# Two head norms moved into the attention units, two down-projection slabs rounded one stage earlier, and three norms of 256 tokens computed token by token

**Profiler page.** How to read it: one execution, slowest core, us unless ns; L and a number is a source line. 1 busy time by engine, 2 the same in 40 slices (tenths; PEclk the granted TensorE clock), 3 DMA queues, 4 the chain that set the end, 5 groups by cost and what they waited for, 6 DMA issues and landing times.

```text
span 2646.0 us, 39338 instructions
## 1 busy us (share of the span) xinstructions
PE 2490.5 (94%) x15336; PEld 2167.7 (82%) x15336; DVE 1215.7 (46%) x2576; ACT 1128.6 (43%) x2371; POOL 1493.4 (56%) x1318
## 2 busy tenths in 40 slices
PE   7889999998899999999999999989989999888998
PEld 6679997885588888888878787888868888888998
DVE  3545502236737888774242112122364888743211
ACT  2345534115526786773032002042364667544532
POOL 1018775770354554544975788764234666666876
PEclk9999999999999999999989999989999999999999
DMA  7566453237622212214323323333544322264554
GB/s 204 173 182 176 135 133 119 88 94 241 195 88 72 72 56 64 80 47 151 101 69 96 96 96 95 89 102 96 160 148 120 88 80 80 80 175 135 184 159 112
DMA packets 388966, 312.98 MB, mean 118 GB/s; under 512 B 12576, under 2 KB 374082, under 8 KB 387778
## 3 DMA queue, kind: packets, MB, share of 16 engines
q1 hardware_dynamic: 385874, 297.75, 38.1%
q10 hardware_dynamic: 2352, 12.59, 1.2%
q0 software_dynamic: 576, 0.43, 0.2%
HBM read 303.40 MB, written 7.34 MB: 117 GB/s over the span
## 4 chain that ended last, share of the span: by engine, by line
PE 72%; DVE 9%; POOL 8%; issue 5%; ACT 2%; DMA 2%; POOLq 1%; SPq 0%; DVEq 0%; ACTq 0%
PE PS L696 36%; PE PS L1077 9%; POOL rounded L2642 8%; PE PS L754 4%; PE PS L1084 3%; PE PS L719 3%; DVE mid_a L2385 2%; PE PS L1205 2%; PE PS L1118 2%; PE PS L654 2%; PE PS L1127 2%; PE PS L996 1%; PE PS L1008 1%; PE PS L908 1%; DVE mid_v L2439 1%
## 5 line engine op out<-in xcount | busy, mean ns | idle before, releaser
L2642 POOL TENSOR_TENSOR rounded<-ring,rounded 128x512 fp32r<-128x512 f32 (+1 forms) x872 | 1112.1, 1308 | 784.0 <-ACT rounded L1330 452.7
L696 PE MATMUL PS<-rounded 128*128 128x256 f32 (+1 forms) x6864 | 1150.4, 330 | 28.6 <-DVE rounded L2579 8.1
L696 PEld LDWEIGHTS PS<-rounded 128*128 128x128 f32 x6864 | 1028.8, 192 | 146.1 <-issue 16.5
L2665 POOL TENSOR_TENSOR rounded<-ring,constants 128x512 fp32r<-128x512 f32 x216 | 229.4, 1093 | 273.9 <-PE PS L696 141.7
L1077 PE MATMUL PS<-rounded 128*128 128x512 f32 (+1 forms) x1536 | 346.5, 382 | 12.7 <-POOLq L2612 7.6
L1077 PEld LDWEIGHTS PS<-rounded 128*128 128x128 f32 x1536 | 277.7, 190 | 68.2 <-POOLq L2612 7.9
L1330 ACT ACTIVATE rounded<-ring 128x2048 fp32r<-128x2048 f32 (+1 forms) x99 | 179.8, 1822 | 162.2 <-DMA ring<-in_w_mlp_dram 59.5
L2385 DVE SCALAR_TENSOR_TENSOR mid_a<-PS,V,mid_a 128x510 f32<-128x510 f32 (+3 forms) x256 | 182.1, 714 | 28.2 <-ACT mid_a L1657 20.7
L1695 ACT ACTIVATE rounded<-constants,mid_v 128x128 fp32r<-128x128 f32 x384 | 150.0, 391 | 0.0
L1695 ACT ACTIVATE rounded<-constants,big 128x128 fp32r<-128x128 f32 x384 | 150.0, 391 | 0.0
L1084 PE MATMUL PS<-rounded 128*128 128x256 f32 x1152 | 147.7, 286 | 0.0
(11 more groups left out here) (263 smaller groups left out, 3042.4 us busy)
## 6 DMA issues: line engine op xcount, KB each, us to landing
ring<-in_w_mlp_dram SPq DMA_DIRECT2D x64, 1024.0 KB, 5.6
ring<-in_w_in_dram SPq DMA_DIRECT2D x56, 1024.0 KB, 5.4
ring<-in_ada_w_dram SPq DMA_DIRECT2D x48, 1024.0 KB, 5.3
ring<-in_w_in_dram SPq DMA_DIRECT2D x81, 512.0 KB, 4.1
ring<-in_w_up_dram SPq DMA_DIRECT2D x44, 512.0 KB, 5.1
ring<-in_w_ssd_o_dram SPq DMA_DIRECT2D x16, 1024.0 KB, 5.7
ring<-in_w_out_dram SPq DMA_DIRECT2D x12, 1024.0 KB, 5.2
ring<-in_w_down_dram SPq DMA_DIRECT2D x16, 704.0 KB, 4.8
```

Of the source, the lines that this page charges most:

```text
L696: mm = pe.matmul(PS[:, b, 0:cols], w[:, k, m * P:(m + 1) * P], x(half * kt + k), start=(half == 0 and k == 0 and n_pass == 0), stop=(half ...
L2642: ins = pool.tensor_tensor(lo[:, r], raw[:, r], hi[:, r], ALU.subtract)
L2665: ins = pool.tensor_tensor(hi[:, r], raw[:, r], ones[:, 0:1].broadcast_to([P, 512]), ALU.mult)
```

**Timings so far.**

| what | value |
|---|---|
| time, median of 3 runs | 2650.56 us (2649.21 to 2650.8) |
| profiled execution: time, span | 2647.76 us, 2646.0 us |
| busy PE / DVE / ACT / POOL | 94% / 46% / 43% / 56% |
| chain that ended last: PE / DVE / POOL / issue | 72% / 9% / 8% / 5% |
| norms of 256 tokens, all in the chain | 3 (L1303 at 190.6, 2431.5 and 2635.4 us) |

**Task.**

```python
def rms_norm(x, g):
    xf = x.astype(jnp.float32)
    y = xf * lax.rsqrt(jnp.mean(xf * xf, axis=-1, keepdims=True) + NORM_EPS)
    return (y * g.astype(jnp.float32)).astype(x.dtype)
...
        qa = apply_axial_rope(rms_norm(qa, qa_norm_g), tables)
        ka = apply_axial_rope(rms_norm(ka, ka_norm_g), tables)
        out_a = global_gqa_attention(qa, ka, va)
        out_b = dilated_mixture_attention(rms_norm(qb, qb_norm_g), rms_norm(kb, kb_norm_g), vb)
        mixed = jnp.concatenate([rms_norm(out_a, outa_norm_g), rms_norm(out_b, outb_norm_g)], axis=-1)
        x = x + mixed @ w_out
        x = x + conv_ffn(rms_norm(x, norm2_g), w_up, conv_w, conv_b, w_down)
...
def conv_ffn(h, w_up, conv_w, conv_b, w_down):
    u = h @ w_up
    ...
    gate, val = u[..., :D_FF], u[..., D_FF:]
    return (jax.nn.gelu(gate) * val) @ w_down
...
        xl = xl + mod_l[5] * sq_relu_mlp(modulate(xl, norm_mlp_g[l], mod_l[3], mod_l[4]), w_mlp1[l], w_mlp2[l])
...
    return rmsnorm(xl, final_norm_g)
```

**Patch.** Head tiles 12 and 13 are left out of the norms ahead of the units and are normed one at a time by DVE in rounds 3 and 5 of the loop over the units; `sq1` moves so that the units' buffers do not overwrite it. The first two down slabs are rounded by ACT within the last two of the 22 up tiles, between the convolution's middle tap and the gelu; the order of the down slabs' buffers changes with it. The norms of 256 tokens (`norm2_g`, the second layer's `norm_mlp_g_2`, the final one) take the form that those of 512 tokens had.

```diff
-        sq1 = view(big2, 0, 14, SEQ)
+        sq1 = view(big2, 18 * SEQ, 14, SEQ)
...
-        down_at = slabs_at("mid_a", "mid_o")
+        down_at = [AT["mid_o"] + SLAB, AT["mid_a"], AT["mid_a"] + SLAB, AT["mid_o"]]
...
             def mean_square(k, sq, cols):
 
                 pe.wait_ge(*c.need(squares))
-                if cols == T:
-                    mm = sums_by_token(k, sq, k == 0)
-                else:
-                    mm = pe.matmul(PS[:, 4, 0:cols], ones, sq[:, k, 0:cols], start=(k == 0), stop=(k == KT - 1))
+                mm = sums_by_token(k, sq, k == 0, cols // P)
                 if k == KT - 1:
                     mm.then_inc(*c.made(mean_sq))
-                    if cols == T:
-                        spread_rms()
+                    spread_rms(cols // P)
...
             def root(cols):
 
                 act.wait_ge(*c.need(mean_sq))
-                ms, to = (PS[:, 4, 0:TT], stat[:, 204:204 + TT]) if cols == T else (PS[:, 4, 0:cols], PS[:, 4, 0:cols])
-                act.activation(to, ms, ACT.Sqrt, scale=1.0 / D, bias=eps[:, 0:1]).then_inc(*c.made(rms_ready))
+                n = cols // P
+                act.activation(stat[:, 204:204 + n], PS[:, 4, 0:n], ACT.Sqrt, scale=1.0 / D, bias=eps[:, 0:1]).then_inc(*c.made(rms_ready))
...
                 round_slab(ups, 3 + j, up_at)
+                if j >= FFT - 2:
+                    round_slab(downs, j - (FFT - 2), down_at, down_words)
                 act.wait_ge(*c.need(taps_done))
...
-            for n in range(len(downs)):
+            for n in range(2, len(downs)):
                 round_slab(downs, n, down_at, down_words)
...
                 dve.wait_ge(*c.need(rms_ready))
                 rstd = PS[:, 4, :]
-                if cols == T:
-                    step(dve.reciprocal(stat[:, 208:208 + TT], stat[:, 204:204 + TT]))
...
-                else:
-                    step(dve.reciprocal(rstd[:, 0:cols], rstd[:, 0:cols]))
-                    settle()
+                n = cols // P
+                step(dve.reciprocal(stat[:, 208:208 + n], stat[:, 204:204 + n]))
+                settle()
+                for t in range(n):
+                    dve.tensor_scalar(y_diag[:, t, :], ident, stat[:, 208 + t:209 + t], None, ALU.mult)\
+                        .then_inc(*c.made(rms_diag))
+                dve.wait_ge(*c.need(rms_spread))
...
-            for n in range(3, 7):
+            for n in range(3, 6):
                 norm_heads(n)
+
+            def norm_head(j):
+                if j % 2 == 0:
+                    dve.wait_ge(*c.need(head_rms))
+                step(dve.reciprocal(sq1[:, j, :], sq1[:, j, :]))
+                settle()
+                dve.scalar_tensor_tensor(out=raw1[:, j, :], in0=raw1[:, j, :], scalar=col(gains[j]), in1=sq1[:, j, :],
+                                         op0=ALU.mult, op1=ALU.mult).then_inc(*c.made(head_normed))
...
                     weights1(u - 1)
                     settle()
                     settle(a_ready)
+                if u in (3, 5):
+                    norm_head(12 + (u - 3) // 2)
```

More of the change, by code:

```diff
@@ L768, in mean_square, with sums_by_token, spread_rms @@
                 pe.wait_ge(*c.need(squares))
-                if cols == T:
-                    mm = sums_by_token(k, sq, k == 0)
-                else:
-                    mm = pe.matmul(PS[:, 4, 0:cols], ones, sq[:, k, 0:cols], start=(k == 0), stop=(k == KT - 1))
+                mm = sums_by_token(k, sq, k == 0, cols // P)
                 if k == KT - 1:
                     mm.then_inc(*c.made(mean_sq))
-                    if cols == T:
-                        spread_rms()
-            def sums_by_token(k, sq, first):
-                for t in range(TT):
+                    spread_rms(cols // P)
+            def sums_by_token(k, sq, first, n_tok=TT):
+                for t in range(n_tok):
                     mm = pe.matmul(PS[:, 4, t:t + 1], sq[:, k, t * P:(t + 1) * P], ones[:, 0:1], start=first and t == 0,
-                                   stop=(k == KT - 1 and t == TT - 1))
+                                   stop=(k == KT - 1 and t == n_tok - 1))
                 return mm
-            def spread_rms():
-                for t in range(TT):
+            def spread_rms(n_tok=TT):
+                for t in range(n_tok):
                     pe.wait_ge(*c.need(rms_diag))
@@ L1489, in taps @@
                 act.activation(PS[:, (tile0 + 2 * j) % 4, 0:SEQ], cv1[:, j % 2, 0, :], ACT.Gelu_apprx_tanh).then_inc(*c.made(gate_act))
+            down_words = FFT // 2 * P
             for j in range(FFT):
                 taps(j)
-            down_words = FFT // 2 * P
             tile[0] += 2 * FFT
             c.skip(dve_freed, 2 * FFT)
-            for n in range(len(downs)):
+            for n in range(2, len(downs)):
                 round_slab(downs, n, down_at, down_words)
```

**After the run.** The edit hardly moved the run time (-0.45%).

The change made the kernel faster, by nearly twice what was forecast (6.8 us): 2638.05 us (median of 5 runs, 2630.67 to 2639.48) against 2650.14 us (2649.21 to 2650.8), a ratio of 0.9955 with a 95% interval of 0.9943 to 0.9967. The profiled execution took 2639.16 us.

The account below looks back on a forecast made before the run. TensorE was taken as the bound almost everywhere, waiting in short gaps for other engines; 3.4 + 2.1 + 1.2 - 0.7 = 6.0 us, plus half of up to 1.5 us for slow matmuls, gave 2643.8 us, range 2640.5 to 2647.8.

Parts of the forecast that it names:

- First units: Wait ahead of the first units: with the last head pair's norm gone, DVE's first maximum can begin 3.4 us earlier.
- the head norms done later: Two late head norms, about 2.2 us of DVE each, fall into A units with some 2 us slack; nothing counted back.
- The slow matmuls behind that wait: PE's first matmuls after the units' wait ran at half pace; a shorter wait may spare up to 1.5 us, half counted.
- Up to down: Start of the down stage: first slab rounded one tile earlier, so PE waits for DVE alone; gain 2.1 us.
- The way to the other side: Late head norms and roundings stall PE 2 us in each of four places, down stage's gain lost: 2653 us; slower 0.04.
- The norms: Three norms of 256 tokens: small steps and half the spread replace the reciprocal; 0.4 us each, 1.2 us, less 0.7.
- dearer sums: First norm of 256 tokens: seven sums inside the matmul stream cost about 0.1 us more each, 0.7 us back.

**Why the prediction was wrong.**

The change shortened the waits of TensorE that were forecast, and the two larger of them gave what was forecast. The prediction fell short by what it said of the norms of 256 tokens: their part gave 5.2 us where 0.5 was counted.

- **First units: right.** Forecast 3.4 us from norming the last pair of heads later, so that DVE takes the first units' maximum earlier. The trace shows 3.45, and with the two late head norms alone the kernel took 2645.98 us against 2649.77. That the head norms done later cost nothing was right as well: the units behind are no longer than before.
- **The slow matmuls behind that wait: half counted, by luck near.** The up to 1.5 us were counted half. The stretch from there to the output projection took 51.6 us before, 50.1 in two of the three traces with the late head norms and 51.6 in the third.
- **Up to down: right.** Forecast 2.1 us from rounding two down slabs a stage earlier. PE started 2.30 us earlier, released by DVE, and with the slabs alone the kernel took 3.0 us less (0.5 to 5.3 by the interval).
- **The way to the other side did not come.** Stalls of 2 us in four places were priced with the down stage's gain lost; each of the three parts alone made the kernel faster. Added up, that way gives about 2654 us and not 2653, on which nothing hangs.
- **The norms: the step that failed.** The sum was 0.4 us for each of three norms less 0.7 for dearer sums in the matmul stream. The dearer sums cost 0.02 us each and not 0.1, and the chain behind the first norm's sums became 0.8 us shorter and not 0.4, as the spread (the matmuls that bring the norm back to all rows) took 0.72 us where half of the 512-token spread, 1.05, had been reckoned. The second norm gave 0.2 to 0.7 us (the stretch of PE around it took 28.15 us before and 27.5 to 27.9 with the token form) and the last 0.3 to 0.8 (4.07 us from the last update of the activations to the norm's products before, 3.28 to 3.79 with the token form). So in the two traces of the whole change the three make about 1.2 and 2.0 us, the dearer sums counted. But with the norms by token alone the kernel took 5.2 us less (2.9 to 9.8 by the interval), and with the first of them alone 7.4 (4.2 to 9.3) and, in a second series, 6.3 (1.6 to 6.4).
- **What stood in its place.** Most of that is not the norm, but a term that the prediction put at nothing: what a longer PE program does to the stages behind it. With the norm in its old form and ten useless matmuls behind its sums the kernel took 2642.58 us against 2650.41, 7.8 us less (2.9 to 10.1 by the interval). What the ten matmuls and the first norm's token form share is a PE program longer by the same 20 matmul records. With it, instruction fetches fall elsewhere against the weight loads of later stages: one fetch that fell into the last load of the output weights, at 2401.7 us, left it, the load landed in 4.9 us instead of 6.1, and about 1.1 us was won, 2.2 ms behind the edit, in every trace with the first norm by token or the ten matmuls and in none of the others. A fetch moved out of a second load too, at 2570.8 us, which landed in 5.6 to 5.9 us instead of 6.8.

So the main cause of the measured 12 us is the sum of the shortened waits, 3.4 + 2.3 + 1.2 to 2.0, or 7 to 8 us by the traces, and a rest of 4 to 5 us that belongs to no step of the computation. For that rest it is shown that it comes with a PE program longer by 20 matmuls, and without the new norm.

The traces also show where most of it lies. Between the same two instructions of POOL, at 2399 and 2610 us, the kernel before takes 210.2 us, the kernel with ten matmuls 4.2 less and the kernel with the first norm alone 3.8 less in each of its two traces, though nothing in that stretch was edited; with 24 more waits it is 0.8 less. In the two traces of the whole change it is 3.9 and 4.0 less, of which the second norm is 0.2 and 0.6. The moved fetches at the two loads are 1.5 to 2.3 us of this. About 1 us more, from 2443 to 2470 us, is not tied to the program's length: with the late head norms alone and with the slabs alone it came as well (1.2 and 1.4 us). What is left, some 1 us, stays open.

The granted clock does not explain the rest. Over the 168 timed runs with a clock on record a run is about 1.2 us shorter for each 0.001 that its mean granted clock is higher (an estimate, fitted to the runs). At one clock of 0.973 that fit puts the kernel before at 2649.0 us, the first norm alone at 2643.7 and 2644.3, the ten matmuls at 2643.4 and the 24 waits at 2649.4, each with an error of 0.4 to 0.8 us. So a higher clock made up some 2 of the 7.8 us of the ten matmuls, and the rest stands. That the program with 24 more waits gained nothing fits, since its fetches stayed in both loads; but it had been forecast to move them, and as it lengthens the program less than the matmuls do, how far a longer program must reach is not shown.

The range failed for the same reason: it allowed only for errors in the waits (2640.5 to 2647.8) and nothing for what the length of the program does elsewhere, nor for the spread of the kernel before itself, of which three runs had shown 1.6 us and 27 runs showed 14.

**What to carry to other kernels.**

A wait of the bounding engine that another engine's in-order work sets is worth what the trace shows between the two starts, as long as the moved work finds room off the path; two of three terms came out to within 0.3 us that way. An edit that changes how many instructions an engine has can also move what lies behind it against the instruction fetches; ten matmuls that nobody reads were worth 7.8 us here (2.9 to 10.1), and the fetches that left two loads some 2 us of it. Before a small gain is put down to a rewrite, run the old code with as many idle instructions of the same kind in the same place.

**What the runs showed of the hardware.**

An instruction fetch among a load's packets went with a later landing. For the last load of the output weights, 1 MB, it was 6.1 to 6.4 us with one packet of the instruction queue in it and 4.9 to 5.0 without. Over all eleven traces, loads of 1 MB with no other load beside them and a whole fetch of queue q8 between issue and landing took 5.6 us in the median against 5.0 without (output weights, 10 and 72 loads), 6.0 against 5.4 (feed-forward weights of the second block, 16 and 497) and 6.4 against 5.7 (output weights of its state-space part, 12 and 74). The page counts 106 such packets, 1.74 MB, over the kernel before. The Trainium skill ("Runtime: NRT & Kernel Launch", section "Instruction fetch mechanics") has each engine's instruction memory refilled in blocks of 16 KiB while the program runs. The trace agrees: each of the 106 packets moved 16,384 bytes, and they fall all through the execution.

Where the clock falls differs from trace to trace. Busy time and granted clock (PEclk) after, in the first down tile, in a tile from 345 us on, and in the start of the up stage (columns: stretch, its us, then busy us of PE, PEld, DVE, ACT and POOL, PEclk, DMA share, GB/s):

```profile
324.25:334.95 10.70, 10.70 (x68) 10.70 (x69) 3.12 (x3) 1.18 (x1) 8.78 (x8) 0.73 0.01 2
345.20:353.40 8.20, 8.20 (x71) 8.20 (x70) 0.00 (x0) 3.28 (x3) 7.60 (x7) 1.00 0.59 151
194.00:200.00 6.00, 6.00 (x42) 6.00 (x41) 1.87 (x5) 3.21 (x6) 2.59 (x3) 0.76 0.92 220
```

The first down tile, behind a wait shortened from 5.8 to 3.5 us, ran at a mean of 0.73, a mix of the two levels 1.2 and 2.4 GHz, and took 10.7 us; behind the longer wait of the kernel before it had 0.84 and took 9.5. The tile at 345 us, at 1.00 throughout, took 8.0; the one in its place before had 0.82 and took 9.5. So in this pair one tile lost 1.2 us and the next won 1.5. The shorter wait is not shown to be the reason: the first tile took 10.7 to 10.8 us in all three traces with the slabs rounded early, but also 10.6 and 10.7 in both with the first norm alone, behind a wait of 5.8 us, and 9.5 to 9.8 in the other six; and in the second trace of the whole change the next tile took 9.5 again. The Trainium skill ("TensorE: Matmul & The Clock Gate", section "What's actually happening") calls the throttled state the default, which activity releases; the trace agrees, with 0.73 right behind a wait and 1.00 later.
